# Grouping ScalarE's logarithms and exponentials in an RWKV-7 scan, and turning modulation rows a slot later

## What was changed

The logarithm and exponential of the key's root (slot 3 of the preparation) and those of the group norm (slot 3 of the post-processing, one slot ahead of the former) become one function, which does both logarithms and then both exponentials, in slot 3 behind the copies of the stages. VectorE now reads the variance sum from PSUM, scales it and adds the epsilon; ScalarE's second logarithm reads that from SBUF. VectorE's multiply by the group norm's root and the operation behind it move a slot later. A modulation row is turned two slots behind its sums where it was one, the rows stand two slots apart (four in the last pair, where it was three), and the projection's fillings are spread over fewer slots.

```diff
 def fill_plan():
-        first, last = (period * j if j else -TILE_LAG), period * (j + 1) - TILE_LAG
+        first, last = (period * j if j else -TILE_LAG), period * (j + 1) - 2 * ADA_PAIR - 1
...
-        for s, n in enumerate(ada_batch(j), last):
-            plan.setdefault(s, []).append(("ada", n, 0, 0))
-            plan.setdefault(s + 1, []).append(("turn", n, 0, 0))
+        for i, n in enumerate(ada_batch(j)):
+            plan.setdefault(last + 2 * i, []).append(("ada", n, 0, 0))
+            plan.setdefault(last + 2 * i + 2, []).append(("turn", n, 0, 0))
     for i, n in enumerate(ada_batch(N_PAIR - 1)):
-        s = period * (N_PAIR - 1) + 3 * i + 1
+        s = period * (N_PAIR - 1) + 4 * i + 1
         plan.setdefault(s, []).append(("ada", n, 0, 0))
-        plan.setdefault(s + 1, []).append(("turn", n, 0, 0))
+        plan.setdefault(s + 2, []).append(("turn", n, 0, 0))
...
 def vector_rwkv_post(led, m, V_, g, t):
-    elif t == 4:
+    elif t == 3:
+        ve.wait_ge(*when("var_sum", g))
+        ts(m.RV, around[:, P:2 * P], 1.0 / C64, ALU.mult, GN_EPS, ALU.add, steps=[("var_read", g)])
+    elif t == 5:
         ve.wait_ge(*when("gn_std", g))
         tt(QO, QO, m.RV, ALU.mult, ("qn_used", g))
         stt(QO, QO, m.vec("rwkv_lnx_w", j), m.BON[:, g % 4, :], ALU.mult, ALU.add)
-    elif t == 5:
         ve.wait_ge(*when("gate_sum", g))
...
             if post:
-                scalar_rwkv_post(ac, led, m, act, *post, prep)
+                scalar_rwkv_post(ac, led, m, act, *post)
+            if s % TILE_LAG == 3:
+                scalar_rwkv_roots(ac, led, m, act, prep[0] if prep else None, post[0] if post else None)
...
 def scalar_rwkv_prep(ac, led, m, act, g, r):
-    elif r == 3:
-        ac.wait_ge(*when("kk_clamped", g))
-        act(m.RN, m.RN, ACT.Ln, scale=KK_SCALE)
-        act(m.RN, m.RN, ACT.Exp, ("kk_norm", g), scale=-0.5, bias=m.eps[:, 2:3])
...
 def scalar_rwkv_post(ac, led, m, act, g, t):
         ac.wait_ge(*when("centered", g))
+        if g:
+            ac.wait_ge(*when("var_sum", g - 1))
         act(m.SQo, m.QO[:, g % 2, :], ACT.Square, ("qo_sq", g))
-    elif t == 3:
-        if prep:
-            ac.wait_ge(*when("kk_clamped", prep[0]))
-        if g:
-            ac.wait_ge(*when("qn_used", g - 1))
-        ac.wait_ge(*when("var_sum", g))
-        act(m.RV, m.banks[:, 5, P:2 * P], ACT.Ln, ("var_read", g), scale=1.0 / C64, bias=m.eps[:, 1:2])
-        act(m.RV, m.RV, ACT.Exp, ("gn_std", g), scale=-0.5)
+def scalar_rwkv_roots(ac, led, m, act, prep, post):
+    when = led.when
+    if prep is not None:
+        ac.wait_ge(*when("kk_clamped", prep))
+        act(m.RN, m.RN, ACT.Ln, scale=KK_SCALE)
+    if post is not None:
+        ac.wait_ge(*when("var_read", post))
+        act(m.RV, m.RV, ACT.Ln)
+    if prep is not None:
+        act(m.RN, m.RN, ACT.Exp, ("kk_norm", prep), scale=-0.5, bias=m.eps[:, 2:3])
+    if post is not None:
+        act(m.RV, m.RV, ACT.Exp, ("gn_std", post), scale=-0.5)
```

More of the change, by code:

```diff
@@ L2117, in vector_rwkv_post @@
 def vector_rwkv_post(led, m, V_, g, t):
-    ve, tt, stt = (V_[x] for x in ("ve", "tt", "stt"))
+    ve, tt, ts, stt = (V_[x] for x in ("ve", "tt", "ts", "stt"))
     when, around, QO = led.when, m.banks[:, 5, :], m.QO[:, g % 2, :]
@@ L3024, in scalar_rwkv_prep, with scalar_rwkv_post @@
         act(m.E2, m.Lc, ACT.Exp, ("e_l", g), scale=DECAY)
-    elif r == 3:
-        ac.wait_ge(*when("kk_clamped", g))
-        act(m.RN, m.RN, ACT.Ln, scale=KK_SCALE)
-        act(m.RN, m.RN, ACT.Exp, ("kk_norm", g), scale=-0.5, bias=m.eps[:, 2:3])
-def scalar_rwkv_post(ac, led, m, act, g, t, prep):
+def scalar_rwkv_post(ac, led, m, act, g, t):
     when = led.when
```

## What the kernel has to compute

```python
kk = heads(k * W['rwkv_k_k'])
kk = kk / jnp.maximum(jnp.sqrt(jnp.sum(kk * kk, axis=-1, keepdims=True)), 1e-12)
...
def step(S, inp):
    r_t, w_t, k_t, v_t, kk_t, a_t = inp
    sa = jnp.einsum('bhvk,bhk->bhv', S, kk_t)
    S = (S * w_t[:, :, None, :]
         - sa[..., None] * (kk_t * a_t)[:, :, None, :]
         + v_t[..., None] * k_t[:, :, None, :])
    return S, jnp.einsum('bhvk,bhk->bhv', S, r_t)
...
mu = jnp.mean(o, axis=-1, keepdims=True)
var = jnp.mean(jnp.square(o - mu), axis=-1, keepdims=True)
on = ((o - mu) * lax.rsqrt(var + GN_EPS)).reshape(B_, T, D_A)
on = on * W['rwkv_lnx_w'] + W['rwkv_lnx_b']
...
mod = cond @ W['w_ada'][layer] + W['b_ada'][layer]
```

## The kernel as it stood

| what | before |
|---|---|
| time, median of 3 runs | 2806.6 us |
| the profiled execution: time, span | 2801.04 us, 2799.3 us |
| the 8 cores' spans | 2782.6 to 2799.3 us |
| busy share of TensorE, its weight loads, VectorE, ScalarE | 83%, 72%, 45%, 32% |
| granted TensorE clock, slowest core | 0.886 |
| TensorE busy from 300 to 600 us | 224.56 us |
| VectorE and ScalarE busy from 300 to 600 us | 137.58 us, 148.41 us |
| logarithm of a tile's root, exponential with a bias | 368 ns, 402 ns |

### One profiled run, no edit

How to read it: one execution, slowest core, us unless ns; L and a number is a source line. 1 busy time by engine, 2 the same in 40 slices (tenths; PEclk the granted TensorE clock), 3 DMA queues, 4 the chain that set the end, 5 groups by cost and what they waited for, 6 DMA issues and landing times.

```text
span 2799.3 us, 46883 instructions; the slowest of 8 cores (2782.6 to 2799.3 us)
## 1 busy us (share of the span) xinstructions
PE 2333.0 (83%) x19789; PEld 2008.1 (72%) x19789; DVE 1257.5 (45%) x2539; ACT 900.1 (32%) x1600; POOL 70.9 (3%) x128
## 2 busy tenths in 40 slices
PE   4887777777867669786898999999999899977696
PEld 2555545545545558775798999999999899855596
DVE  2215435535534434787335545454545660054311
ACT  2435545545544542121315121212121242132101
POOL 1000000000000011000000000000000000012100
PEclk8889878879966679788998999999999999988798
DMA  7200030030132211200210111010101010033594
GB/s 236 77 31 2 16 99 2 17 99 2 36 117 91 78 29 35 77 1 31 91 46 31 56 35 61 31 61 31 61 31 61 30 46 16 31 113 121 188 288 142
DMA packets 150293, 185.17 MB, mean 66 GB/s; under 512 B 4426, under 2 KB 138961, under 8 KB 149828
## 3 DMA queue, kind: packets, MB, share of 16 engines
q1 hardware_dynamic: 142568, 161.54, 18.3%
q0 software_dynamic: 6624, 19.99, 2.2%
q10 hardware_dynamic: 892, 0.65, 0.1%
HBM read 176.01 MB, written 6.14 MB: 65 GB/s over the span
## 4 chain that ended last, share of the span: by engine, by line
PE 61%; DVE 14%; ACT 10%; issue 6%; DMA 1%; POOL 0%; DVEq 0%; ACTq 0%; another core or an unknown queue 0%; POOLq 0%
PE banks L800 59%; ACT L2535 3%; DVE work L1659 3%; DVE x_buffer L1665 2%; DVE mix_buffer L1659 2%; ACT mix_buffer L2535 2%; PE banks L804 2%; DVE w_lo L1659 1%; ACT work L2538 1%; DVE work L1665 1%; ACT work L2535 1%; DVE work L1668 1%; DVE mix_buffer L1665 1%; DVE mix_buffer L2432 1%; ACT h_buffer L2535 1%
## 5 line engine op out<-in xcount | busy, mean ns | idle before, releaser
L1665 DVE SCALAR_TENSOR_TENSOR x_buffer<-banks,modT,x_buffer 128x684 f32<-128x684 f32 (+2 forms) x408 | 234.4, 575 | 135.9 <-PE banks L800 124.4
L800 PE MATMUL banks<-h_buffer,weight_ring 128*128 128x342 f32 (+1 forms) x672 | 260.8, 519 | 9.3 <-ACT h_buffer L2535 7.4
L800 PE MATMUL banks<-work 64*64 64x64 f32 (+7 forms) x3192 | 218.6, 279 | 58.2 <-DVE work L1659 37.3
L800 PE MATMUL banks<-h_hi,w_hi 128*128 128x342 f32 (+1 forms) x1152 | 246.6, 322 | 22.4 <-DVE h_lo L1659 19.6
L1659 DVE TENSOR_TENSOR work<-work 128x128 f32<-128x128 f32 (+6 forms) x247 | 133.8, 542 | 280.4 <-ACT work L2535 273.3
L800 PEld LDWEIGHTS banks<-work 64*64 64x64 f32 (+4 forms) x3192 | 164.6, 161 | 114.8 <-DVE work L1659 57.0
L800 PE MATMUL banks<-h_lo,w_hi 128*128 128x342 f32 (+1 forms) x1152 | 245.9, 322 | 0.0
L800 PE MATMUL banks<-h_hi,w_lo 128*128 128x342 f32 (+1 forms) x1152 | 245.9, 322 | 0.0
L2535 ACT ACT_TABLE_LOAD x151 | 193.7, 1283 | 67.9 <-PE banks L800 27.5
L800 PEld LDWEIGHTS banks<-h_hi,w_hi 128*128 128x128 f32 x1152 | 195.3, 190 | 25.7 <-issue 25.7
L800 PEld LDWEIGHTS banks<-h_hi,w_lo 128*128 128x128 f32 x1152 | 195.6, 190 | 0.0
(11 more groups left out here) (280 smaller groups left out, 3748.6 us busy)
## 6 DMA issues: line engine op xcount, KB each, us to landing
weight_ring<-in_w_ada SPq DMA_DIRECT2D x48, 1024.0 KB, 5.6
weight_ring<-in_w_up SPq DMA_DIRECT2D x32, 1024.0 KB, 5.9
weight_ring<-in_w_down SPq DMA_DIRECT2D x32, 1024.0 KB, 5.7
weight_ring<-in_diff_w_qkv SPq DMA_DIRECT2D x12, 1024.0 KB, 5.0
weight_ring<-in_w_out SPq DMA_DIRECT2D x8, 1024.0 KB, 7.7
weight_ring<-in_w_in_ab SPq DMA_DIRECT2D x12, 512.0 KB, 4.9
x_spill<-x_buffer SPq DMA_DIRECT2D x1, 4112.0 KB, 24.1
x_buffer<-x_spill SPq DMA_DIRECT2D x1, 4112.0 KB, 13.7
```

Of the source, the lines that this page charges most:

```text
L800: return nc.tensor.matmul(out, lhsT, rhs, start=start, stop=stop)
L1665: do(v.scalar_tensor_tensor(out=out, in0=x, scalar=s, in1=y, op0=o1, op1=o2), *steps)
```

## Forecast, written ahead of the run

The prediction took the recurrent scan to be bound by engines waiting for each other, with table loads on the chain. From 2806.6 us it took 35 us for loads and 40 us for rows: about 2731 us, range 2682 to 2776.

## Timing with the edit

Faster: a run takes 3.9% less time than it did.

The changed kernel is faster: the ratio to the kernel before is 0.9607, with a 95% interval of 0.958 to 0.9635. It took 2693.73 and 2694.72 us, against 2802.57 to 2806.6 us before, about 110 us less where about 75 us were forecast. The two medians, 2768.66 and 2805.19 us, hold executions in which the cores of one die ran at a lower granted clock, so the ratio and the times given in this document leave those out.

A forecast was written before the change was run, and what follows sets the result against it.

The forecast's parts named there:

- What bounds the scan: Recurrent scan: no engine is full, each waits for another; all four table loads of a 22.9 us tile stand on the chain.
- The table loads, forecast at 35 us: Scan tiles: two of four loads go, 2.57 us; after later logarithms and VectorE's delays about 1.1 us stays, over some 31 tiles.
- The rows, forecast at 40 us: Scan: turning modulation rows a slot later nearly removes TensorE's 81.0 us in 26 waits for ScalarE's copy; half is counted.
- the next wait of the ring: Scan: TensorE, freed of the waits for rows, then meets its wait for VectorE behind the key, 45.0 us in all.
- The halving: Scan: only half of TensorE's 81.0 us of waits for copied rows counted as won, about 40 us.
- The denser filling adds no work: Scan slots: packing the projection's filling matmuls into fewer slots adds no work; no time was counted for it.
- The way to miss it: Scan: delayed group-norm operations and denser filling lengthen the chain's last slot, waits only move; about 2800 us; within 2%: 0.26.

## Review

### Why the prediction came out as it did

The forecast was 2731 us, with a range of 2682 to 2776 us; the changed kernel took 2694 us. The direction and the range held. The gain was 110 us instead of 75 us, and the term that was mis-sized is that of the modulation rows.

**The main cause.** The new plan of the modulation rows gives the larger part: with the plan alone the kernel ran at a ratio of 0.9703, and the scan, from 187 us to its end, took 760.2 us instead of 841.9 us, 81.7 us less. The grouped roots alone gave a ratio of 0.9854, and a scan of 786.1 us, 55.8 us less. Together the two gave 109.3 us, so they overlap by 28 us. Some 18 us of the overlap are busy time of TensorE, which the roots alone cut by 15.0 us, the plan alone by 36.5 us and both together by only 33.4 us. Part of the reason is seen: a row's copy on ScalarE waits behind the table loads that the grouping removes. With the roots alone TensorE's wait for the copied rows fell from 81.0 to 60.0 us; under the new plan it was 24.3 us with all the loads and 30.4 us with the roots grouped, so there the grouping took nothing more off it.

**What bounds the scan: right, but for one reading.** It was read as a ring of waits with no full engine. All of the gain lay in the scan; the rest of the kernel took 1770 us before and 1773 us after. The prediction also said that only ScalarE works from a tile's first table load to the end of its last exponential. That is so of the chain of waits alone: in these 7.63 us TensorE was busy for 6.38 us and VectorE for 2.66 us.

**The table loads, forecast at 35 us: right in mechanism, and the size depends on what else is there.** Two of a tile's four loads were to go, less what the roots' new place behind the slot's copies and VectorE's delayed operations cost. It was counted over 31 tiles; 29 lost two loads each (58 in all). On top of the new plan the roots gave 760.2 - 732.6 = 27.6 us; alone they gave 55.8 us. Both halves of that balance were measured. With four loads put back at the new place, the group norm's root first, the scan took 810.4 us, 77.9 us more than the changed kernel: 2.7 us for each of the 29 tiles. Against the plan alone, which has the same four loads at the old place, it was 50.3 us longer, 1.7 us for each of these tiles: that is what the place, VectorE's added operation and its delayed ones cost together. At the old place the first two loads ran while TensorE worked and before ScalarE's three copies of the slot; at the new place ScalarE stood idle 1.96 us ahead of those copies and all the loads followed them. Putting the key's root first among four loads didn't save the gain either (60.5 us slower than the changed kernel on the same chip), since VectorE then waited another 1.91 us for the group norm's root in the same slot.

**The rows, forecast at 40 us: this step failed.** The prediction counted half of TensorE's 81.0 us of waiting for copied rows, on the ground that TensorE would meet the next wait of the ring instead. On top of the roots the plan gave 786.1 - 732.6 = 53.5 us, alone 81.7 us. The halving had no measurement behind it, and the whole 81.0 us would have forecast the plan alone. That match is in part luck: the waits for rows did not nearly vanish, as the prediction said, since 24.3 us of them stayed, and 36.5 of the 81.7 us were busy time, which the forecast left out. Three things were missed:
- TensorE's busy time fell too. With the plan alone the 8,586 matmuls that the trace has of the scan took 589.2 us instead of 625.6 us. So 36.5 of the plan's 81.7 us were busy time and 45.2 us were idle time. In the crowded tile that the next point tells of, the granted clock was 0.68 on average, 0.50 for matmuls behind a wait of 5.45 us, and the 16 matmuls of a row took 1.93 us there against 1.07 us at the higher level. What makes the clock fall in that tile wasn't isolated by a run. Under the new plan the number of loads hardly moved the busy time (589.2 and 589.3 us with four loads a tile, 592.2 us in the changed kernel); under the old plan grouping the roots took 15.0 us off it.
- The rows crowded one tile in each of the first three pairs of heads. A tile with six rows, one in each slot, took 42.73 us between neighbours of 22.55 and 22.31 us, of which 15.0 us were waits for rows. With rows two slots apart no tile stood out. With the roots grouped, the wider spacing and the new spread of the projection's matmuls gave 27.3 us, 22.0 us of it in these three pairs; the two were not taken apart.
- The later turn brought the other 26.2 us, 15.0 us of it in the last pair of heads (182.0 us against 167.0 us), where the rows were not crowded. With the plan alone this pair gave 29.0 of the 81.7 us.

**The next wait of the ring: it was there, as said, but cost less.** The wait for VectorE's copy behind the key was 47.8 us, against 45.0 us. With the roots alone it did grow, from 49.6 to 67.2 us between 240 and 1020 us.

**The denser filling adds no work: not tested by itself.** The number of matmuls is the same, but the slots that carry more of them grew. In the second pair, four tiles with filling and no rows took 89.8 us with the new spread and 86.8 us with the old, both with grouped roots and on one chip.

**The way to miss it**, that saved loads and waits only turn into others, happened in part with the roots alone, where the wait for VectorE's copy grew by 17.6 us and the wait for rows fell by 21 us; the scan was 55.8 us shorter even so.

### What to carry to other kernels

A wait that TensorE meets again and again costs more than its own length when TensorE's matmuls behind it run at the lower clock, so don't discount it without a measurement: here half of 81.0 us was counted, and the plan alone gave 81.7 us, 36.5 us of them busy time. Look also at the length of the step that carries an added job: the crowded tile was 20 us longer than its neighbours, where the named waits in it were 15 us. Moving an operation next to another of its table pays for the loads it saves, but the place has its own price (50 us here, against 78 us of loads), so try the place with the loads left in before crediting either. Gains of two changes that shorten the same queue don't add.

The Trainium skill, page "ScalarE: Activation LUTs", section "Table sets: the hidden batching unit", says to batch calls by table set rather than by function; the 93 loads instead of 151 agree. The same section says that one set holds both exponential and logarithm, so that the pair needs one load; in this program's traces every change between the two has a load, and a single set for both was not tried.

### What was not expected of the hardware

- A wait can cost twice: behind an idle stretch of 5.45 us TensorE's granted clock was 0.50, and the 16 matmuls of a modulation row took 1.93 us, against 1.07 us for the 16 of another row at the higher level. The length of the last wait doesn't decide it alone: the 1.07 us stood behind a wait of 1.74 us, and behind one of 1.41 us it was 1.93 us.
- A table load took 1.28 us in the trace, and the logarithm behind it began 0.02 us after its end (496.47 + 1.28 = 497.75, start 497.77). The Trainium skill, page "ScalarE: Activation LUTs", section "What ACT_TABLE_LOAD costs", gives 1283 ns for the load, which agrees, and a further 1380 ns of drain for a switch, about 2.66 us in all. The trace doesn't show that drain between a load and its neighbours, and the measurement stands: the 58 loads put back cost 77.9 us of time, 1.34 us a load, and with the key's root first 60.5 us, 1.04 us a load.
